# Norms per token tile behind two residual additions, and an expert query's weights split at another place

## The diff under test

Both norms are taken tile by tile: tile 0 is added, squared, rooted and scaled before the last addition of tile 1; TensorE transposes by tile; high and low parts are made by tile, the low parts behind the scaling of tile 1. On ScalarE, the copies of two ring units are put between the steps of the cross-attention norm. The high part of `wq` is made in two halves, around the evacuation of `J_XQ`; its low part (`query_rest`) is put ahead of the cut of the attention output.

```diff
+            def tile_transposes(xn_at, full):
+                for tt in range(TT):
+                    pe.wait_ge(xn_ready.sem, xn_at(tt + 1))
+                    for half in range(2):
+                        for i in range(4):
+                            c = (4 * half + i) * P
+                            t = nc.tensor.transpose(M[2 * tt + half][:, i * P:(i + 1) * P], xn[:, tt, c:c + P], ident)
+                        t.then_inc(full.sem, 1)
...
-                            pe.wait_ge(hT_ready.sem, at(hT_ready, ready + kt // 2 + 2))
+                            need = kt // 4 + 3 if by_tile else kt // 2 + 2
+                            pe.wait_ge(hT_ready.sem, at(hT_ready, ready + need))
...
+            def tile_hi(L, tt, full, gain):
+                for half in range(2):
+                    act.wait_ge(xT_full.sem, xT_full.at(L, full + 2 * tt + half + 1))
...
+            def tile_rms(L, tt, first):
+                act.wait_ge(tile_ms.sem, tile_ms.at(L, first + tt + 1))
+                A(root[:, tt:tt + 1], ms[:, tt:tt + 1], ACT.Sqrt).then_inc(tile_root.sem, 1)
...
+                weights_hi(U_XQ + 1)
+                tile_rms(L, 0, 0)
+                weights_hi(U_XQ + 2)
+                tile_hi(L, 0, 8, pr("g_x"))
                 weights_hi(U_XQ + 3)
-                norm_root(ms_ready.at(L, 3), 1)
-                norm_hi(lambda k: xT_full.at(L, 8 + k), pr("g_x"))
+                tile_rms(L, 1, 0)
+                tile_hi(L, 1, 8, pr("g_x"))
+                act.wait_ge(wq_in.sem, wq_in.at(L, 16))
+                act.wait_ge(unit_used.sem, unit_used.at(L, U_XQ + 1))
+                A(w_hi[:, 0, :], wq[:, 0, :], ACT.Copy)
                 evac(J_XQ, qxT)
+                A(w_hi[:, 1, :], wq[:, 1, :], ACT.Copy).then_inc(wq_hi.sem, 1)
...
-                act.wait_ge(unit_used.sem, unit_used.at(L, U_XO))
-                peer_hi(0)
-                norm_root(ms_ready.at(L, 4), 1)
-                norm_hi(lambda k: xT_full.at(L, 12 + k), None)
+                for tt in range(TT):
+                    tile_rms(L, tt, 2)
+                for tt in range(TT):
+                    tile_hi(L, tt, 12, None)
...
-                add_all(J_WO)
-                norm_rows(x, root_ready.at(L, 3))
-                norm_T(lambda k: hi_made.at(L, 6 + k), pr("g_x"))
+                def add_and_norm(j, first, row_gain, made, gain):
+                    add_to_x(j, 0, 0)
+                    add_to_x(j + 1, 1, 0)
+                    add_to_x(j + 2, 0, 1)
+                    tile_squares(0)
...
+                    tile_row(0, first, row_gain)
+                    add_to_x(j + 3, 1, 1)
+                    tile_squares(1)
+                    tile_row(1, first, row_gain)
+                    for tt in range(TT):
+                        tile_lo(tt, made, gain)
+
+                add_and_norm(J_WO, 0, None, 6, pr("g_x"))
...
+                query_rest(L, 0)
                 for tt in range(TT):
                     dve.wait_ge(ox_full.sem, ox_full.at(L, tt + 1))
...
-                query_rest(L, 0)
-                add_all(J_XO)
...
-                norm_rows(x, root_ready.at(L, 4), gain=gnat)
-                norm_T(lambda k: hi_made.at(L, 10 + k), None)
+                add_and_norm(J_XO, 2, gnat, 10, None)
```

More of the change, by code:

```diff
@@ L231, in build @@
         out_done = sig("out_done", 0)
-        ms_ready, root_ready = sig("ms_ready", 4, 1), sig("root_ready", 4, 1)
+        ms_ready, root_ready = sig("ms_ready", 2, 1), sig("root_ready", 2, 1)
         xn_ready = sig("xn_ready", 8, 2)
+        tile_ms, tile_root = sig("tile_ms", 4), sig("tile_root", 4)
         xT_full, hi_made, hT_ready = sig("xT_full", 16, 4), sig("hi_made", 14, 4), sig("hT_ready", 12, 4)
@@ L444, in _, with tile_T @@
             ALLP = slice(None)
-            def tile_T(out, w, i, kts, src, k0=0, ready=None):
+            def tile_T(out, w, i, kts, src, k0=0, ready=None, by_tile=False):
                 for kt in range(kts):
@@ L458, in tile_T, with columns_T @@
                 return m
-            def columns_T(j, n, src, ready=None, between=None):
+            def columns_T(j, n, src, ready=None, between=None, by_tile=False):
                 out = job(j)
@@ L466, in columns_T @@
                     tile_T(out[:, i * SEQ:(i + 1) * SEQ], unit(n + i), 0, KT, src,
-                           ready=ready if i == 0 else None).then_inc(unit_used.sem, 1)
+                           ready=ready if i == 0 else None, by_tile=by_tile).then_inc(unit_used.sem, 1)
             def narrow_T(j, n, k0):
@@ L520, in peer_query @@
                     if first and half == 0 and kt % 4 == 0:
-                        pe.wait_ge(hT_ready.sem, hT_ready.at(L, 10 + kt // 2))
+                        pe.wait_ge(hT_ready.sem, hT_ready.at(L, 8 + kt // 4 + 3))
                     q = slice(kt * SEQ + half * P, kt * SEQ + (half + 1) * P)
@@ L761, in _ @@
                            merged if c == 0 else None)
-                transposes(lambda k: xn_ready.at(L, 4 + k), xT_full)
-                columns_T(J_XQ, U_XQ, hT, ready=4)
+                tile_transposes(lambda k: xn_ready.at(L, 4 + k), xT_full)
+                columns_T(J_XQ, U_XQ, hT, ready=4, by_tile=True)
                 out_of(J_XQ)
@@ L795, in _ @@
                            lambda v, tt: pe.wait_ge(ox_ready.sem, ox_ready.at(L, tt + 1)))
-                transposes(lambda k: xn_ready.at(L, 6 + k), xT_full)
+                tile_transposes(lambda k: xn_ready.at(L, 6 + k), xT_full)
                 for half in range(2):
@@ L815, in norm_root @@
                 A(root, ms, ACT.Sqrt).then_inc(root_ready.sem, 1)
+            def tile_hi(L, tt, full, gain):
+                for half in range(2):
+                    act.wait_ge(xT_full.sem, xT_full.at(L, full + 2 * tt + half + 1))
+                    ts = slice(tt * P, (tt + 1) * P)
+                    src = M[2 * tt + half][:, :].rearrange("p (i t) -> p i t", i=4)
+                    if gain is None:
+                        i = A(h_hi[:, 4 * half:4 * half + 4, ts], src, ACT.Copy)
+                    else:
+                        for k in range(4):
+                            kt = 4 * half + k
+                            i = A(h_hi[:, kt, ts], src[:, k, :], ACT.Copy, scale=gain[:, kt:kt + 1])
+                    i.then_inc(hi_made.sem, 1)
+            def tile_rms(L, tt, first):
+                act.wait_ge(tile_ms.sem, tile_ms.at(L, first + tt + 1))
+                A(root[:, tt:tt + 1], ms[:, tt:tt + 1], ACT.Sqrt).then_inc(tile_root.sem, 1)
             def sin_cos(frac, s, c, hs, sign, between=None):
@@ L1652, in _, with tile_row @@
-                norm_T(lambda k: hi_made.at(L, 6 + k), pr("g_x"))
+                def tile_row(tt, first, gain):
+                    dve.wait_ge(tile_root.sem, tile_root.at(L, first + tt + 1))
+                    V.reciprocal(rstd[:, tt:tt + 1], root[:, tt:tt + 1])
+                    dve.drain()
+                    if gain is None:
+                        i = TS(xn[:, tt, :], x[:, tt, :], rstd[:, tt:tt + 1], None, ALU.mult)
+                    else:
+                        i = STT(xn[:, tt, :], x[:, tt, :], rstd[:, tt:tt + 1], gain, ALU.mult, ALU.mult)
+                    i.then_inc(xn_ready.sem, 1)
@@ new lines, in tile_squares, with tile_lo @@
+                def tile_squares(tt):
+                    dve.drain()
+                    row_squares(x, tt)
+                    dve.drain()
+                    TS(ms[:, tt:tt + 1], ssq[:, tt:tt + 1], 1.0 / D, EPS, ALU.mult, ALU.add).then_inc(tile_ms.sem, 1)
+                def tile_lo(tt, made, gain):
+                    for half in range(2):
+                        dve.wait_ge(hi_made.sem, hi_made.at(L, made + 2 * tt + half + 1))
+                        ks, ts = slice(4 * half, 4 * half + 4), slice(tt * P, (tt + 1) * P)
+                        src = M[2 * tt + half][:, :].rearrange("p (i t) -> p i t", i=4)
+                        if gain is None:
+                            i = TTn(h_lo[:, ks, ts], src, h_hi[:, ks, ts].bitcast(F32), ALU.subtract)
+                        else:
+                            for k in range(4):
+                                kt = 4 * half + k
+                                i = STT(h_lo[:, kt, ts], src[:, k, :], gain[:, kt:kt + 1], h_hi[:, kt, ts].bitcast(F32),
+                                        ALU.mult, ALU.subtract)
+                        i.then_inc(hT_ready.sem, 1)
@@ new lines, in add_and_norm @@
+                def add_and_norm(j, first, row_gain, made, gain):
[3 more added lines that the diff above has]
+                    tile_squares(0)
+                    if row_gain is not None:
+                        dve.wait_ge(gnat_in.sem, gnat_in.at(L, 16))
+                        V.tensor_copy(eid[:, 3:4], layer_base)
+                    tile_row(0, first, row_gain)
[4 more added lines that the diff above has]
+                        tile_lo(tt, made, gain)
@@ L1670, in _ @@
```

(7 more changed lines are left out.)

## The program it belongs to

```python
def rmsnorm(x, g):
    xf = x.astype(jnp.float32)
    y = xf * lax.rsqrt(jnp.mean(xf * xf, axis=-1, keepdims=True) + EPS)
    return (y * g.astype(jnp.float32)).astype(x.dtype)
...
        x = x + merged @ w_o[i]
        x = x + memory_cross_attention(rmsnorm(x, norm_xattn[i]), rmsnorm(mem, norm_mem[i]), xa_wq[i], xa_wkv[i], xa_wo[i])
        x = x + peer_ffn(rmsnorm(x, norm_ffn[i]), peer_wq[i], peer_k1[i], peer_k2[i], peer_u[i], peer_v[i])
```

## The kernel as it stood

| | before |
|---|---|
| median of 3 runs | 2178.55 us (2168.74 to 2180.14) |
| the profiled execution | 2174.57 us |
| its span | 2172.8 us |
| TensorE busy | 1806.6 us (83%) |
| VectorE busy | 1527.7 us (70%) |
| ScalarE busy | 984.3 us (45%) |
| GpSimd busy | 902.1 us (42%) |

### One profiled run, no edit

How to read it: one execution, slowest core, us unless ns; L and a number is a source line. 1 busy time by engine, 2 the same in 40 slices (tenths; PEclk the granted TensorE clock), 3 DMA queues, 4 the chain that set the end, 5 groups by cost and what they waited for, 6 DMA issues and landing times.

```text
span 2172.8 us, 26301 instructions
## 1 busy us (share of the span) xinstructions
PE 1806.6 (83%) x7490; PEld 1095.8 (50%) x7490; DVE 1527.7 (70%) x3151; ACT 984.3 (45%) x2371; POOL 902.1 (42%) x646
## 2 busy tenths in 40 slices
PE   5999997488788788787889999874888888788886
PEld 5868996344244244332458699863343343343332
DVE  5895385676877876867758934846777777778765
ACT  5447443344444444444444464442444444444443
POOL 1016765134344444344410176832444444444462
PEclk9999999789999999999999999986999999999999
DMA  4334443199999999999933443514999999999997
GB/s 179 116 129 137 153 165 126 65 422 421 422 422 422 422 422 422 422 421 420 395 107 116 135 151 132 184 47 178 421 421 421 422 422 422 422 422 422 419 412 299
DMA packets 103429, 655.95 MB, mean 302 GB/s; under 512 B 11440, under 2 KB 11440, under 8 KB 35504
## 3 DMA queue, kind: packets, MB, share of 16 engines
q0 software_dynamic: 73728, 536.90, 59.5%
q1 hardware_dynamic: 29616, 117.98, 15.9%
HBM read 652.74 MB, written 2.10 MB: 301 GB/s over the span
## 4 chain that ended last, share of the span: by engine, by line
PE 19%; DVE 11%; DMA 11%; issue 3%; ACT 2%; DVEq 2%; POOL 2%; ACTq 0%; POOLq 0%
DMA arena<-in_table,idx 11%; PE psum L545 8%; PE psum L404 3%; DVE psum L1313 2%; PE psum L405 2%; PE psum L406 2%; POOL arena L352 1%; PE psum L403 1%; DVE arena L1504 1%; ACT gates L1064 1%; DVE xn L1117 1%; PE psum L416 1%; DVE arena L1471 0%; ACT small L1061 0%; PE psum L719 0%
## 5 line engine op out<-in xcount | busy, mean ns | idle before, releaser
L545 PE MATMUL psum<-arena,gates 128*128 128x512 f32 x2048 | 1004.1, 637 | 264.6 <-ACT gates L1064 263.9
L352 POOL DMA_INDIRECT arena<-in_table,idx x512 | 600.3, 1173 | 815.2 <-PE psum L545 602.9
L1313 DVE CUSTOM_DVE_ANT_0 psum<-arena,xn 128x1024 f32<-128x1024 f32 x512 | 631.7, 1234 | 290.1 <-DMA arena<-in_table,idx 258.0
L545 PEld LDWEIGHTS psum<-arena,gates 128*128 128x128 f32 x2048 | 387.3, 200 | 848.6 <-ACT gates L1064 485.4
L371 POOL TENSOR_TENSOR w_lo<-ring,w_hi 128x1024 fp32r<-128x1024 f32 x112 | 290.9, 2613 | 352.7 <-ACT w_hi L881 352.2
L1059 ACT ACTIVATE small<-small 128x1 f32<-128x1 f32 x512 | 102.7, 201 | 558.8 <-DVE small L1313 558.3
L404 PE MATMUL psum<-h_hi,w_hi 128*128 128x256 f32 x800 | 240.4, 300 | 3.0 <-DVE h_lo L1163 2.9
L405 PE MATMUL psum<-h_lo,w_hi 128*128 128x256 f32 x800 | 226.7, 283 | 0.0
L406 PE MATMUL psum<-h_hi,w_lo 128*128 128x256 f32 x800 | 226.6, 283 | 0.0
L1064 ACT ACTIVATE gates<-const,small 128x128 f32<-128x128 f32 x512 | 205.6, 402 | 36.4 <-issue 0.9
L881 ACT ACTIVATE w_hi<-ring 128x1024 fp32r<-128x1024 f32 x112 | 118.0, 1065 | 115.8 <-PE psum L406 93.1
(11 more groups left out here) (299 smaller groups left out, 2123.3 us busy)
## 6 DMA issues: line engine op xcount, KB each, us to landing
ring<-in_units SPq DMA_DIRECT2D x176, 512.0 KB, 3.5
zs<-in_wq SPq DMA_DIRECT2D x16, 1024.0 KB, 8.9
arena<-in_table,idx POOLq DMA_INDIRECT x512, 12.8
par<-in_par SPq DMA_DIRECT2D x2, 799.0 KB, 6.4
arena<-in_mem SPq DMA_DIRECT2D x1, 1024.0 KB, 6.5
x<-in_x SPq DMA_DIRECT2D x1, 1024.0 KB, 8.6
memT_scratch<-arena SPq DMA_DIRECT2D x1, 1024.0 KB, 5.0
uT<-in_g_ffn SPq DMA_DIRECT2D x2, 512.0 KB, 6.0
```

What stands on the lines that cost most here:

```text
L352: pool.indirect_dma_start(out=rows[:, k % SLOTS, :], out_offset=None, in_=table_d, in_offset=bass.IndirectOffsetOnAxis(ap=idx[:, tt, k:k + ...
L545: m = nc.tensor.matmul(M[2 * tt + half][:, :], diag[:, k % 4, :], rows[:, k % SLOTS, D + half * HALF:D + (half + 1) * HALF], start=(first ...
L1313: V.tensor_tensor_reduce(out=junk, in0=rows[:, s, 0:D], in1=xn[:, tt, :], scale=1.0, scalar=0.0, op0=ALU.mult, op1=ALU.add, accum_out=act_ ...
```

## Forecast, written ahead of the run

Two stretches of some 30 us per layer, where short VectorE, ScalarE and TensorE steps wait for each other, were taken to pass shifts through whole. +2.0 - 1.6 + 0.4 = +0.8 us per layer, +1.6 in all: 2179 us, range 2169 to 2188.

## Timing with the edit

Run time went up by 0.51%.

| | before | after |
|---|---|---|
| median of 6 runs | 2174.97 us (2168.74 to 2180.14) | 2186.25 us (2180.48 to 2191.90) |
| ratio | 1 | 1.0051, 95% interval 1.0030 to 1.0073 |
| the profiled execution, and its span | 2174.57 us, 2172.8 us | 2180.48 us, 2178.7 us |

The account below looks back on a forecast made before the run.

Parts of the forecast that it names:

- the cross norm's +2.0 us: Cross-attention norm: VectorE's low-part operations, ending at 1441.6 before, would end at 1443.6, +2.0 us per layer.
- The forecast's own way to a slower end: Both GpSimd subtractions cost their whole 2.38 us, added trips exposed in both norms: some 5 us per layer, 2190 us.
- Stalls of VectorE under GpSimd's subtractions: Cross-attention norm: tile 0's squares lose 1.25 us; tile 1's squares and scaling stall 1.2 and 1.9 us.
- Moved subtraction of the expert query's weights: Cross attention: the 2.28 us subtraction fits VectorE's idle time before the attention output's cut, -1.6 us per layer.
- Expert norm: Tile 1's squares wait 1.1 us for tile 0's scaling and ScalarE trip; splitting returns part, net +0.4 us per layer.

## Afterwards

### Why the prediction was right in sign per part and too low in sum

The kernel went from 2174.97 to 2186.25 us, ratio 1.0051 with an interval of 1.0030 to 1.0073. Forecast were 2179 us, a loss of 0.8 us per layer, and 86% for a time within half a per cent. The measured time lies inside the range of 2169 to 2188, but the loss, 9.4 us in the traces and 11 in the times against 1.6, is six to seven times the forecast one, and just past the half per cent, an outcome that had been given 6%. That the time fell inside the range is in part luck: the range is 19 us wide, and the forecast started from a median of three runs of the kernel before, 2178.55 us, which six runs put 3.6 us lower.

**Main cause.** Most of the loss is the cross-attention norm taken tile by tile. With this norm alone put back to both tiles at once, the kernel took 2177.03 us, ratio 1.0006 in place of 1.0051. The largest mechanism of the whole loss is TensorE's clock behind the norms' pauses: with extra products in these pauses, whose results nobody reads, and nothing else altered, the changed kernel took 2175.54 us, ratio 1.0001, and its cross query's product 5.98 us instead of 7.55 and 8.55. The same filler in the kernel before brought only 0.9985. So at full clock the change costs 0.0016, 3.5 us; the other 7.6 us of the 11 are clock. The intervals of these four ratios, above all that of the changed kernel (plus or minus 0.0022), leave this share between a fifth and all of the loss. The traces say the same with less scatter. From the third residual addition of the output projection to the evacuated cross query, the change cost 8.2 us in the two layers together without filler and 4.2 with filler in both kernels. From the third addition of cross attention's output to the first routing step it cost 4.3 and 1.0. The difference, 7.3 us, is clock.

The page "TensorE: Matmul & The Clock Gate" of the Trainium skill (Part 1, What's actually happening) says that the slow level is the default and activity lifts it. The traces agree: the granted clock was 1.00 in all four products with filler in front, and 0.66 to 0.79 behind split transposes with pauses. In the kernel before, too, the transposes ahead of the cross query's product in layer 1 ran at 0.50, and the clock was back at 1.00 when the product began. The change moved this return into the product.

**The step that failed** is the cross norm's +2.0 us: the forecast took the end of VectorE's low parts, 2.0 us later, for the whole cost and let the product behind it run as before. The low parts ended 1.5 us later, near enough. But the product now began 2.6 us later, as it overlapped less with the low parts, and took 7.55 and 8.55 us instead of 6.55, so that the stretch from the third addition to the evacuated query grew by 3.65 and 4.56 us. With TensorE at full clock in both kernels it grew from 17.6 to 19.7, by 2.1 us, which is the size forecast. No term for the clock was in the sum. The forecast's own way to a slower end, whole subtractions of 2.38 us exposed and 2190 us, is not what happened either: the stalls were near their forecast sizes.

**Stalls of VectorE under GpSimd's subtractions: right.** Forecast were 1.2 and 1.9 us on tile 1's squares and scaling and 1.25 us back on tile 0's; measured 1.47 (2.70 against 1.23), 1.85 (2.60 against 0.75) and 1.25. With the two subtractions held until tile 1's rows were scaled, both steps fell to 1.23 and 0.75 us and the kernel to 2180.44 us, ratio 1.0020; at full clock the same edit saved 0.0021, 4.6 us. "SBUF — State Buffer" of the Trainium skill (Who interferes with whom) says that a VectorE instruction with two SBUF inputs contends with a GpSimd instruction that reads SBUF. The squares, which read `x` twice, agree: begun 0.7 us after the subtraction, they ended 1.1 us behind its end. The addition with a PSUM operand agrees as well: it overlapped the subtraction by 0.6 us, and neither took longer (0.68 and 2.35 us).

**Moved subtraction of the expert query's weights: right in kind, somewhat too large.** The 2.28 us piece moved into VectorE's idle time. Forecast were -1.6 us per layer; between the evacuated query and cross attention's third addition the changed kernel gained 0.6 and 2.5 us, 1.5 in the mean. Alone, with both norms as before, this part gave 2174.13 us, ratio 0.9987, 2.8 us less (1.8 by the medians), with 0.6 and 1.2 us gained there. Some 0.6 us per layer came back behind the expert norm, where the expert query's product took 6.85 and 6.88 us at clocks 0.86 and 0.85 instead of 6.20 and 6.34 at 0.99 and 0.94. This loss was not in the forecast either.

**Expert norm: the same miss, smaller.** Forecast were +0.4 us per layer. The stretch from cross attention's third addition to the first routing step grew by 2.1, of which the moved subtraction alone accounts for 0.6. Adding this norm to the moved subtraction raised the ratio from 0.9987 to 1.0006, some 4 us (2.9 by the medians), and the stretch by 1.9 and 2.4 us. In the changed kernel its query's products took 7.89 and 7.34 us at clocks 0.73 and 0.79. With filler in both kernels the stretch is 18.84 against 18.32 us, +0.5, again the forecast size.

The shares are not additive: a stall also lengthens TensorE's pause. What the order by tile costs by itself shows where both kernels have filler and the two subtractions are held: the stretches of the two norms are then still 0.6 and 0.5 us longer per layer than with both tiles at once, 2.2 us in all. In the cross norm's, tile 1's root waits 1.80 us behind ScalarE's work. That kernel took 2172.18 us, ratio 0.9980, against 0.9985 for the kernel before with filler: without stalls and slow clock the change costs nothing that these times can tell.

### What to carry to other kernels

In a tail where TensorE does little between long products, price the product behind it at the clock that its pauses leave, not at the clock of the trace before: here four products of 48 matmuls went from 25.6 to 31.3 us while nothing in them changed. When one engine's chore is moved "into a gap", follow what it releases on other engines: two weight copies of 1.04 and 1.10 us moved on ScalarE let GpSimd's 2.35 us subtractions fall on the two VectorE steps that everything waited for. And time the parts of a combined change apart: one of the three parts here was a small gain (ratio 0.9987 by itself, interval 0.9977 to 0.9997), hidden by two losses.

### What the runs showed of the hardware

Work whose results nobody reads made the kernels faster: 62 extra matmuls per layer brought the changed kernel from 2186.25 to 2175.54 us, 55 per layer brought the one before from ratio 1 to 0.9985. The filler takes nothing away, and what shortened in the traces are TensorE's own steps at a granted clock of 1.00: the cross query's product from 7.55 and 8.55 us to 5.98, a group of eight transposes from 1.97 us to 1.09.

The clock behind a pause is also not the same from pass to pass. In the kernel with only the expert query's split moved, the same instructions for the cross query ran at 1.00 in layer 0 (6.55 us) and at 0.70 in layer 1 (8.10 us) of one execution, though sixteen transposes in one piece of 3.68 us and a pause of 0.96 us stood in front, as in the kernel before, which had 1.00 in both layers. So one trace of a kernel with such pauses tells the product's time only to about 1.5 us, and even a clean trace may carry this luck.
